# Two convolution steps a batch for the second chunk, and every later piece 12 attention batches earlier

### What does this kernel compute?

```python
def _conv_module(u_hist, conv_w, conv_b, ln_g, ln_b):
    y = lax.conv_general_dilated(u_hist, conv_w[:, None, :], ..., feature_group_count=D_CONV) + conv_b  # width 31
    mu = jnp.mean(y32, -1, keepdims=True); var = jnp.mean(jnp.square(y32 - mu), -1, keepdims=True)
    y32 = (y32 - mu) * lax.rsqrt(var + EPS) * ln_g + ln_b
    return jax.nn.silu(y32)
...
# layer: adaLN, RMSNorm, one projection z = h @ w_in
# columns of z: GLU -> causal convolution module; forgetting attention with 8 heads of 64
mix = jnp.concatenate([conv_out, attn], axis=-1) @ w_out
x = x + g1 * mix
h = _rmsnorm(x, norm2_g) * (1 + sc2) + sh2
x = x + g2 * ((jax.nn.silu(h @ w_gate) * (h @ w_up)) @ w_down)
```

### What does the change do?

Chunk 1 of the convolution runs two of its 8 steps in each batch, not one, so that it takes 16 batches and not 32. Its start goes from batch 40 to 44; chunks 2, 3 and 4 start 12 batches earlier, with their rates kept, and the tables that follow from these move with them. The loop has one iteration less behind the last batch.

```diff
-    RATE = [1, 1, 1, 1, 4]
-    C0 = [8, 40, 72, 104, 142]
+    RATE = [1, 2, 1, 1, 4]
+    C0 = [8, 44, 60, 92, 130]
...
-    LAST = NB + 5
+    LAST = NB + 4
```

### Where does the old version spend its time?

How to read it: one execution, slowest core, us unless ns; L and a number is a source line. 1 busy time by engine, 2 the same in 40 slices (tenths; PEclk the granted TensorE clock), 3 DMA queues, 4 the chain that set the end, 5 groups by cost and what they waited for, 6 DMA issues and landing times.

```text
span 1165.3 us, 20882 instructions; the slowest of 8 cores (1153.8 to 1165.3 us)
## 1 busy us (share of the span) xinstructions
PE 981.2 (84%) x7400; PEld 494.0 (42%) x7400; DVE 413.9 (36%) x792; ACT 440.1 (38%) x779; POOL 190.0 (16%) x271
## 2 busy tenths in 40 slices
PE   0367778797687978787678879999999999999998
PEld 0223334344444443333335554444444444444453
DVE  2665565554234342534236652112211112111111
ACT  2145656565365866668415561111111111000000
POOL 2225354533421322211000000000000000000000
PEclk9989899998699999898889999999999999999999
DMA  9874332125666667550892121295212120432311
GB/s 282 297 240 134 105 109 73 64 81 65 126 127 123 120 119 135 99 78 4 153 341 94 73 83 37 42 163 104 37 37 37 37 37 1 138 112 104 135 56 55
DMA packets 59477, 123.96 MB, mean 106 GB/s; under 512 B 21104, under 2 KB 33904, under 8 KB 55280
## 3 DMA queue, kind: packets, MB, share of 16 engines
q1 hardware_dynamic: 51600, 82.15, 22.7%
q0 software_dynamic: 7200, 36.29, 18.5%
q10 hardware_dynamic: 576, 4.19, 1.1%
HBM read 122.98 MB, written 26.33 MB: 128 GB/s over the span
## 4 chain that ended last, share of the span: by engine, by line
PE 58%; ACT 15%; DVE 9%; issue 8%; DMA 5%; SPq 2%; POOL 2%; ACTq 1%; DVEq 0%; POOLq 0%
PE ps L1169 58%; DMA arena<-xt 3%; ACT arena L732 3%; DVE arena L821 2%; ACT arena L636 2%; DVE arena L958 2%; ACT arena L672 1%; ACT arena L618 1%; DMA arena<-w_ada 1%; SPq L395 1%; ACT arena L681 1%; ACT arena L656 1%; ACT arena L765 1%; ACT arena L780 1%; ACT arena L768 1%
## 5 line engine op out<-in xcount | busy, mean ns | idle before, releaser
L1169 PE MATMUL ps<-arena 128*128 128x512 bf16 (+10 forms) x7064 | 962.3, 306 | 162.2 <-DVE arena L839 28.6
L1169 PEld LDWEIGHTS ps<-arena 128*128 128x128 bf16 (+4 forms) x7064 | 474.8, 104 | 641.9 <-issue 290.6
L732 ACT ACTIVATE arena<-ps 128x1024 bf16<-128x1024 f32 (+1 forms) x160 | 138.6, 891 | 84.2 <-PE ps L1169 83.0
L793 ACT ACTIVATE arena<-ps 128x512 f32<-128x512 f32 (+1 forms) x110 | 57.3, 522 | 250.2 <-PE ps L1169 249.3
L1142 DVE TENSOR_TENSOR arena<-ps,arena 128x512 bf16<-128x512 f32 (+1 forms) x110 | 63.6, 596 | 243.1 <-PE ps L1169 242.9
L1161 DVE SCALAR_TENSOR_TENSOR arena<-ps,arena 128x512 f32<-128x512 f32 x32 | 23.9, 751 | 127.7 <-PE ps L1169 117.4
L587 POOL DMA_DIRECT2D arena<-w_gu x11 | 5.8, 529 | 384.2 <-PE ps L1169 384.2
L636 ACT ACTIVATE arena<-arena 128x128 bf16<-128x128 f32 x112 | 46.1, 482 | 51.4 <-DVE arena L821 51.4
L821 DVE TENSOR_TENSOR arena<-arena 128x1024 f32<-128x1024 f32 (+1 forms) x34 | 45.1, 1327 | 46.8 <-ACT arena L629 46.8
L478 POOL TENSOR_TENSOR arena<-arena 128x512 f32<-128x512 f32 (+1 forms) x34 | 35.4, 1042 | 83.4 <-ACT arena L684 83.4
L1116 DVE SCALAR_TENSOR_TENSOR arena<-ps,arena 128x512 f32<-128x512 f32 x32 | 23.0, 748 | 41.5 <-DMA arena<-xt 22.0
(11 more groups left out here) (112 smaller groups left out, 479.7 us busy)
## 6 DMA issues: line engine op xcount, KB each, us to landing
arena<-xt SPq DMA_DIRECT2D x32, 512.0 KB, 17.4
arena<-w_gu POOLq DMA_DIRECT2D x11, 1024.0 KB, 8.5
arena<-arena SPq DMA_DIRECT2D x256, 33.8 KB, 4.1
arena<-w_ada POOLq DMA_DIRECT2D x16, 512.0 KB, 7.0
x_scratch<-arena SPq DMA_DIRECT2D x16, 512.0 KB, 4.6
arena<-x_scratch SPq DMA_DIRECT2D x16, 512.0 KB, 7.2
yp<-arena SPq DMA_DIRECT2D x32, 256.0 KB, 2.1
arena<-w_ada ACTq DMA_DIRECT2D x4, 1024.0 KB, 15.6
```

What stands on the lines that cost most here:

```text
L732: e.activation(out=PT[n % 3][:, 0:w], in_=bank(pair(n), 1024)[:, 0:w], func=AF.Exp).then_inc(*sig("pt", n))
L793: e.activation(out=sil[k % 2][:, 0:n], in_=bank(bank_of("gate", f, ci))[:, 0:n], func=AF.Silu).then_inc(*sig("sil", f, ci))
L1169: return e.matmul(out=out, lhsT=lhsT, rhs=rhs, start=start, stop=stop, skip_group_check=True)
```

### What were the times without the change?

| | before |
|---|---|
| median of 3 runs | 1169.61 us (1168.96 to 1173.69) |
| profiled execution | 1166.8 us, span 1165.3 us on its slowest core |
| PE (TensorE) busy | 981.2 us, 84% of the span |
| ACT (ScalarE) busy | 440.1 us |
| DVE (VectorE) busy | 413.9 us |
| granted TensorE clock, median of each die | 0.955 and 0.951 |

### Faster or slower?

Run time went down by 0.86%.

| | before | after |
|---|---|---|
| median, timed side by side | 1170.86 us | 1161.47 us |
| profiled execution | 1166.8 us | 1160.1 us |
| span of its slowest core | 1165.3 us (core 6) | 1158.5 us (core 3) |
| PE busy | 981.2 us, 84% | 980.6 us, 85% |
| granted TensorE clock, median of each die | 0.955, 0.951 | 0.953, 0.958 |

The ratio of the times is 0.9914, with a 95% interval from 0.9897 to 0.9932: faster by 0.9%, with 9.4 us between the medians. Times in this document are medians of the executions in which both dies ran at about the same granted clock; in some executions, of the kernel before too, the cores of one die show a lower one and the time is 7 to 11% longer, and these are left out.

A forecast was written before the change was run, and what follows sets the result against it. TensorE sets the pace through most of the kernel, a chain of loads at the end of attention. 1169.6 - 10 + 1, with about 1 us gained on layer-norm waits, gives 1159.5 us; 8 in 10 between 1153 and 1166.

The forecast's parts named there:

- The gain at the end: End of attention into output projection: seventh block starts at about 582.3 us, not 592.45, and these 10 us reach the end.
- The part of `w_out`: Start of the output projection: TensorE waited 3.17 us for this load, which would now be issued 12 batches earlier.
- The loop: Attention loop: work only moved, sixteen batches gain a step, sixteen lose one; 1 us charged.
- layer-norm waits: Waits for layer norms at the end: about 1 us to gain.
- Doubling the steps: Sixteen attention batches gain one step of about 0.4 us; not all of 6.4 us may come back, 1 us charged.
- its two terms: Attention loop: 1 us charged for moved convolution steps, about 1 us gained on waits for layer norms at the end.
- The strongest way to be slower: Attention loop: 16 doubled batches cost 0.8 us each, bare ones return nothing; 13 us against 10, 1172.5 us; slower: 0.04.

### Why was the prediction right, and where its parts were not?

**The main cause of the outcome** is that the loads of `w_out` and of the first half of `x1` leave earlier, so that the output projection no longer waits for them. Before, VectorE's first add of the output projection to `x1` started 20.0 to 22.6 us behind the last copy of attention, when the first `x1` tiles had landed; TensorE filled its six PSUM banks and stood 7.5 us. After, the add starts 2.5 to 3.9 us behind that copy, and from the last exponential to the end of the kernel there are 584.6 us, not 597.7 (mean of eight cores). With the `x1` loads alone put back behind attention the kernel took 1172.64 us, not 1161.47, and that part was back at 596.1 us. With the `w_out` load alone put back it took 1171.98 us, and that part 595.2 us. So both are needed: with only one of them early, the end kept 1.6 and 2.5 us of its 13.1.

**The gain at the end, forecast at 10 us, was 13.1 us.** The forecast had TensorE start at the last transpose's copy, do its first six blocks without a wait at the old pace of 13.34 us for 48 matmuls, and carry the time won up to the seventh block unchanged to the end. The early start and the missing waits came so. From the copy's end to the seventh block it was 22.5 us before and 11.5 us after (mean of the eight cores), 11 us won: the 48 matmuls took 10.9 us. The ten blocks behind these took 17.0 us before and 14.8 us after, 2.2 us that the forecast had put at nothing. In these blocks the kernel before paid for its stand in clock: on the core shown the first block behind the 7.5 us took 3.37 us, with a granted clock of 0.53 from 592.40 to 598.20 us, nearly all at the lower of the two levels (1.2 and 2.4 GHz); later blocks, at 1.00, took 1.73 us. The forecast also had these loads leave some 14 us before the end of attention; it was 9.6 us, since the last eight batches, without convolution, take 1.1 us each. That was still enough: the loads had a median of 9.7 us to landing.

**The part of `w_out` was mis-sized.** The forecast knew this load as a wait of 3.17 us. The runs show that it also has to be out of the way of the `x1` loads. When it was issued late again, the `x1` loads, issued as early as in the changed kernel, took 31.6 us (median) to land and not 9.7, with the DMA fully taken, and the add came 12.0 to 22.9 us behind the copy. The tiles that `w_out` had kept back then shared the DMA with the first gate weights, which had left 1.3 to 1.5 us ahead of the copy's end; in the kernel before, the gate weights went out 2.2 us ahead of the `x1` loads. How much of the wait is theirs was not tried.

**The loop, forecast at 1 us longer less 1 us of layer-norm waits, became 6.1 us longer in the profiled execution** (282.3 against 276.2 us; the two kernels that only put a load back, with the same loop, took 280.9 and 280.1 us). Of this, 5.0 us lie from batch 40 on, where the kernels differ (209.2 against 204.2 us). This is the step that failed. The forecast had looked at what moves and not at what the moved pieces land on:

- Doubling the steps costs nearly nothing, as forecast: with the doubling alone the kernel took 1169.63 us, 0.9993 of before. The 20 batches from 40 on took 36.3 us with 12 steps more, not 36.2; that layer-norm work of ScalarE, which fills some of these batches anyhow, is what hides them was not shown.
- The layer norm of chunk 3, moved from batch 140 to 128, lands right behind VectorE's final division of the sample attention in batch 127 (a reciprocal of 3.35 us and 0.87 us of products) and ahead of the modulation add of batch 129. TensorE stood 8.23 us there, before 2.95 us. With the division moved to batch 152, where VectorE has time, it stood 3.67 us and the loop took 275.8 us, 6.5 us less. Of this, 4.6 us are shown at the place itself (10.47 against 5.91 us from one exponential to the next); 1.9 us lie in batches 0 to 39, which the kernels have in common. From batch 40 on the loop was then back at 204.6 us.
- The two middle layer norms moved as well. Batches 60 to 91 and 92 to 123 took 0.8 and 1.5 us more; that it is their meeting with the cache units and modulations of these batches was not tried.
- The swish of chunk 3 and the convolution and layer norm of chunk 4 left the end of the loop, as forecast: batches 136 to 158 took 30.6 us and not 37.1, and batches 124 to 135 took 29.5 us and not 20.7. With the division moved these are 30.7 and 25.0 us, 2.1 us less in all than before, where the forecast had 1 us for the layer-norm waits.

**The sum was right because two errors nearly cancelled.** The end gave 3 us more than forecast, the loop took about 4 to 6 us more than the nothing that its two terms add up to. The forecast of 1159.5 us against 1161.47 us measured was off by 2 us, with neither part at its size; that it came so near is in part luck.

**The strongest way to be slower**, each doubled batch costing 0.8 us more with nothing coming back, did not come: the doubled chunk alone changed nothing.

### What carries over to other kernels?

A wait for one load can be the bill for all the loads in front of it: before the earlier issue of a transfer is valued, list what else is on the DMA in that stretch, and move the whole burst. When pieces of work are shifted in an in-order schedule, look up what each one lands on in its engine's queue; a long operation that used to lie in slack (here a reciprocal) can become a stall when something urgent comes to stand behind it. And a total that comes out right should be checked part by part: here a loss of 4.6 us that could be taken back was hidden in a gain of 13.

### What did the runs show of the hardware that was not expected?

- Loads issued from SyncE were held up by loads issued from GpSimd: eight loads of 512 KB took a median of 9.7 us to land with the DMA to themselves at first, and 31.6 us behind a `w_out` load that had been issued 4 us earlier, with the gate weights coming in on top of both.
- With the `w_out` load late again, so that it, `x1` and the first gate weights came together, the DMA was fully taken at 183 to 196 GB/s; in a stretch of before, when these weights had come in, it moved 342 GB/s (593 to 605 us). The weights are read as 4-byte numbers and written as 2-byte ones, and the trace counts what is written (1024 KB for each of the two loads of `w_out`); whether the reads account for all of the difference was not tried.
- VectorE's reciprocal of 512 elements a partition took 3.35 us, where four differences of 512 took 2.50 us. The Trainium skill, "VectorE: DVE Perf Modes", section "First, the fixed hardware budget", says that the reciprocal is an iterative division with a repeat count of 8; this trace has it at 5.4 times one of those (3.35 against 2.50 / 4).
